# A decoder layer on eight cores: nine whole panels of the second FFN are split into halves

## The edit

Nine of the eleven panels of the second FFN that were whole are taken out of the list and so are split like the others. down2.10.0 and down2.10.1 stay whole, and so do all whole panels of earlier stages. The order of steps, the holds and the tables of late operations stay.

```diff
 WHOLE = {PANEL[s] for s in steps_of("""
-down2.1.0 down2.10.0 down2.10.1 down2.5.1 down2.6.0 down2.7.0 down2.8.0 out.0.1 out.1.1 out.2.1 own.ga1.2
-own.ga1.3 own.gs1.2 own.q1.2 own.z0.2 own.z1.0 own.z1.1 own.z1.3 ssm.0.0 ssm.0.1 ssm.1.0 ssm.1.1 ssm.5.0 ssm.6.0
-up2.0.1 up2.2.2 up2.5.1 up2.6.1
+down2.10.0 down2.10.1 out.0.1 out.1.1 out.2.1 own.ga1.2 own.ga1.3 own.gs1.2 own.q1.2 own.z0.2 own.z1.0 own.z1.1
+own.z1.3 ssm.0.0 ssm.0.1 ssm.1.0 ssm.1.1 ssm.5.0 ssm.6.0
 """)}
```

## What the kernel has to compute

```
x   = x + 1/2 * SwiGLU_1(RMSNorm(x))
h   = RMSNorm(x); p = h @ W_in
A   = Mamba-2 branch (conv, chunked scan, gated group norm)
B   = indexer -> top-k keys -> attention with ALiBi
x   = x + W_o( sigmoid(g_A) * (A @ W_pA) + sigmoid(g_B) * (B @ W_pB) )
x   = x + 1/2 * SwiGLU_2(RMSNorm(x))
out = RMSNorm(x)

def swiglu(x, w_gate, w_up, w_down):
    return (silu(x @ w_gate) * (x @ w_up)) @ w_down
```

## Baseline

| | us |
|---|---|
| three timed runs | 820.77, 804.85, 804.4 |
| their median | 804.85 |
| the profiled execution, its own time | 806.38 |
| its span on the slowest core (core 7) | 804.6 |
| spans of all cores | 798.6 to 804.6 |
| TensorE busy in the span | 791.4 |
| VectorE busy | 476.9 |
| ScalarE busy | 393.7 |
| GpSimd busy | 126.0 |
| moved by DMA | 127.54 MB |

### One profiled run, no edit

One profiled execution on the slowest core, in us unless ns is written; L12 is line 12 of the kernel. 1 busy time (PEld: TensorE's weight loads), 2 busy tenths in 40 slices (PEclk: granted clock), 3 DMA queues, 4 the chain that ended last, 5 costly groups with the idle time before them and its releaser, 6 DMA issues.

```text
span 804.6 us, 9616 instructions; the slowest of 8 cores (798.6 to 804.6 us)
## 1 busy us (share of the span) xinstructions
PE 791.4 (98%) x3616; PEld 621.4 (77%) x3616; DVE 476.9 (59%) x620; ACT 393.7 (49%) x523; POOL 126.0 (16%) x139
## 2 busy tenths in 40 slices
PE   8999999999999999999999999999999999999997
PEld 6688888888888888888886777777788786677774
DVE  2843333333333243333498798898876777769982
ACT  3632223232332232222445465778767586578873
POOL 3122112221222100000240122140030022000000
PEclk8999999999999999999999999999999999999998
DMA  8332332223222322232363357544623789999990
GB/s 213 133 117 93 105 96 89 80 103 104 85 96 72 115 79 96 94 99 88 131 187 127 106 183 226 194 131 152 213 80 131 240 284 313 335 323 343 320 340 26
DMA packets 35806, 127.54 MB, mean 159 GB/s; under 512 B 4192, under 2 KB 4512, under 8 KB 35760
## 3 DMA queue, kind: packets, MB, share of 16 engines
q1 hardware_dynamic: 35424, 126.80, 48.1%
q0 software_dynamic: 192, 0.11, 0.2%
q10 hardware_dynamic: 144, 0.02, 0.0%
HBM read 126.64 MB, written 0.26 MB: 158 GB/s over the span
## 4 chain that ended last, share of the span: by engine, by line
PE 92%; DMA 4%; DVE 1%; ACT 1%; issue 1%; SPq 1%; DVEq 0%; ACTq 0%
PE bank L1382 21%; PE bank L1383 21%; PE bank L1384 21%; PE bank L1413 6%; PE bank L1414 6%; PE bank L1410 5%; DMA raw<-w 4%; PE bank L1504 3%; PE bank L1546 1%; PE bank L1571 1%; PE bank L1578 1%; PE bank L1566 1%; PE bank L1528 1%; PE bank L1523 1%; DVE sqacc L1135 1%
## 5 line engine op out<-in xcount | busy, mean ns | idle before, releaser
L1002 DVE TENSOR_TENSOR wL<-raw,wH 128x1024 fp32r<-128x1024 f32 (+1 forms) x207 | 255.7, 1258 | 190.4 <-ACT wH L737 189.1
L737 ACT ACTIVATE wH<-raw 128x1024 fp32r<-128x1024 f32 (+1 forms) x212 | 214.3, 1039 | 68.3 <-PE bank L1384 57.1
L1382 PE MATMUL bank<-aH,wH 128*128 128x512 f32 (+1 forms) x568 | 226.2, 398 | 3.3 <-DVE aL L1127 3.0
L1383 PE MATMUL bank<-aL,wH 128*128 128x512 f32 (+1 forms) x568 | 222.1, 391 | 0.0
L1384 PE MATMUL bank<-aH,wL 128*128 128x512 f32 (+1 forms) x568 | 222.1, 391 | 0.0
L1382 PEld LDWEIGHTS bank<-aH,wH 128*128 128x128 f32 x568 | 107.7, 190 | 32.2 <-DVE aL L1127 4.7
L1383 PEld LDWEIGHTS bank<-aL,wH 128*128 128x128 f32 x568 | 107.7, 190 | 25.1 <-issue 1.4
L1384 PEld LDWEIGHTS bank<-aH,wL 128*128 128x128 f32 x568 | 107.6, 189 | 24.7
L1382 PE MATMUL bank<-hH,wH 128*128 128x512 f32 x176 | 69.8, 396 | 0.0
L1384 PE MATMUL bank<-hH,wL 128*128 128x512 f32 x176 | 69.8, 396 | 0.0
L1383 PE MATMUL bank<-hL,wH 128*128 128x512 f32 x176 | 69.8, 396 | 0.0
(11 more groups left out here) (268 smaller groups left out, 938.3 us busy)
## 6 DMA issues: line engine op xcount, KB each, us to landing
raw<-w SPq DMA_DIRECT2D x221, 512.0 KB, 5.7
raw<-w SPq DMA_DIRECT2D x16, 448.0 KB, 3.2
xT<-xT_in SPq DMA_DIRECT2D x4, 512.0 KB, 12.8
raw<-w SPq DMA_DIRECT2D x2, 444.0 KB, 3.3
raw<-w SPq DMA_DIRECT2D x1, 296.0 KB, 2.7
outT<-xsk SPq DMA_DIRECT2D x2, 128.0 KB, 1.8
convc<-convc POOLq DMA_DIRECT2D x1, 60.0 KB, 8.1
gains<-gains ACTq DMA_DIRECT2D x1, 16.0 KB, 6.0
```

Source lines behind the costliest of these rows:

```text
L737: A(wH[SPLIT_OF[p]][:, 0:WIDTH[p]], raw[SLOT_OF[p]][:, 0:WIDTH[p]], ACT.Copy).then_inc(hi_done, 1)
L1002: V.tensor_tensor(wL[SPLIT_OF[p]][:, 0:WIDTH[p]], raw[SLOT_OF[p]][:, 0:WIDTH[p]], wH[SPLIT_OF[p]][:, 0:WIDTH[p]].bitcast(F32), ALU.subtrac ...
L1382: mm(out, h, rh(b), start=first and b == 0, stop=False)
L1383: mm(out, h, rl_(b), start=False, stop=False)
```

## Measured

About level: a run takes 0.32% more time than it did.

The changed kernel is slower by 0.3%: a median of 806.62 us (nine runs, 805.58 to 807.63) against 804.39 (nine runs of the kernel before, beside them). The ratio is 1.0032, 95% interval 1.0021 to 1.0042, that is 1.7 to 3.4 us. The forecast was 806.0, 1.2 us above the median then known. A few executions of most kernels ran slowly on part of the chip, such as the one of 820.77 us of the kernel before; the ratios leave them out, the medians do not. In the executions that the profiler recorded the own times are 807.63 and 806.38, the spans 805.9 and 804.6.

A forecast was written before the change was run, and what follows sets the result against it. The prediction took down2.9.1's landing as the bound, tied after the change with VectorE's low halves: +0.3 us plus 1.0 idle gives 1.3, rounded to +1.2, so 806.0 us against the median 804.85; range 802.3 to 811.

The forecast's parts named there:

- What bounded the kernel before: Near the end: down2.9.1's landing at 786.87 and its split hold down2.9.0; 17.7 us from landing to end stay untouched.
- TensorE's 7.1 us: Nine split panels at 0.79 us less each on TensorE; covered by the wait for the landing, so costed at nothing.
- VectorE's sum: Low halves from up2.3.0 to down2.9.1: 63.1 us of work plus 1 us idle, against 55.1 and 8.7 before.
- The overlap of low halves: Successive low halves on VectorE overlap, 1.14 us per step instead of 1.22; without overlap 4.2 us more.
- The opening 1.1 us late: Start of the second FFN: up2.0.1's low half ahead of the residual addition makes the stage start about 1.1 us late.
- The clock: TensorE's gap ahead of down2.9.0 grows to about 1 us; half clock behind it costs 0 to 1.6 us, taken as 0.
- The start term: Start of VectorE's long run: up2.3.0's low half moves from 725.40 to about 726.4 us.
- VectorE and the landing tie: Near the end: VectorE's low halves end at 789.5 without idle time, where the landing holds them at 789.20; chance 0.62.
- TensorE with many short gaps "<- DVE wL": Sign of being right: TensorE shows many short waits for VectorE's low halves that it did not have before.
- VectorE falls behind: Slower rival, low halves from 726 on: kept idle time exceeds about 2 us; 807.2 to 813.9 us, chance 0.24.
- The two others: Gain comes through by earlier landings and VectorE, 800.9 to 803.4 us, chance 0.12; nothing changes at all, 804.85, chance 0.02.

The follow-up runs named there:

- e5: Changed kernel with VectorE writing only 64 of 1024 columns of the nine new low halves: 806.03 us, ratio 1.0007 to the kernel before.
- e8: Kernel before with four of the nine panels split (up2.2.2, up2.5.1, down2.5.1, down2.7.0): 804.68 us, ratio 0.9998.
- e12: Kernel before with up2.0.1 alone split: 808.14 us beside 807.04 for the kernel before on the same chip, ratio 1.0021.
- e7: Kernel before with four low halves (up2.6.2, up2.7.0, up2.8.0, up2.9.0) written twice on VectorE: 806.95 us, ratio 1.0026.
- e1: Changed kernel with up2.0.1 left whole, so eight panels split instead of nine: 806.55 us, ratio 1.0022 to the kernel before.
- e4: Kernel before with VectorE's low half of hidden unit 9 one step earlier, ahead of down2.9.1's: 805.13 us, ratio 1.0016.
- e11: Kernel before with four panels split (up2.2.2, up2.5.1, down2.5.1, down2.7.0) and hidden unit 9's low half one step earlier: 804.9 us, ratio 0.9995.
- e3: Changed kernel with VectorE's low half of hidden unit 9 one step earlier, ahead of down2.9.1's: 806.92 us, ratio 1.0026 to the kernel before.
- e6: Changed kernel with four low halves (up2.6.2, up2.7.0, up2.8.0, up2.9.0) written twice on VectorE: 811.77 us, ratio 1.0082 to the kernel before.
- e9: Changed kernel with six loads bringing only 512 of 1024 columns: 807.06 us, ratio 1.0023 to the kernel before.
- e10: Changed kernel with the nine new low halves 64 columns wide and six loads halved: 803.5 us, ratio 0.9978 to the kernel before.
- e2: Changed kernel with the nine new low halves written by GpSimd instead of VectorE: 819.28 us, ratio 1.0181 to the kernel before.

## Afterwards

### Why the prediction was right or wrong

- **What bounded the kernel before**: the landing of down2.9.1, then its halves. Right: 2.34 us from landing to low half on all eight cores, and back to that in e5 (seven cores) and e8 (six). But it held only half of the cores: ahead of down2.9.0 TensorE waited on cores 0, 3, 4 and 7, for 0.37, 1.50, 0.03 and 0.27 us, and on cores 1, 2, 5 and 6 not at all, as it was itself the later. The forecast read the slowest two. TensorE stood level with the landing, and e12 shows that a late TensorE passes straight through.
- **TensorE's 7.1 us cost and bring nothing.** Right for the change: e5 has them all and is as fast as the kernel before, e8 has four ninths of them and is too.
- **VectorE's sum**, 63.1 us of work and 1 us kept idle. Right: 62.91 and 1.0, a run of 63.87 us where 64.1 was forecast. The run is 63.85 to 63.89 us on all eight cores. The same sum for the kernel before was 1.2 us low: 55.1 us of work and 8.7 idle were reckoned, 56.3 and 7.5 are measured.
- **The overlap of low halves.** Right: six take 6.81 us in the chain after, 1.135 each, while the mean duration of one is 1.215. With no overlap the run would have been 4.2 us longer. The section of the Trainium skill that was weighed there points to a second one on the same page, VectorE: DVE Perf Modes, "Two Vector instructions with no wait between them": a held instruction starts only when every earlier one has finished, held meaning, in the main, that its operands start in another group of 32 partitions than those before it. By that section, which calls this a model, these low halves, alike in their partitions, may overlap, and the 1.135 agrees.
- **The opening 1.1 us late.** Right: 1.14.
- **The clock: the step that failed.** I put its price at the gap ahead of down2.9.0, 0 to 1.6 us, and took 0. It fell due at the opening. I saw the gap of 1.34 us there and the half clock behind it on core 7, added 1.1 us of delay, and never asked whether the gap would grow with it. It grew to 1.80, since the new low half puts the residual addition back by more than TensorE's turn ahead of the gap: from the addition to up2.0.0 there are 1.95 us (710.29 to 712.24), as before (708.25 to 710.21). The cores at half clock grew from two to six. From up2.0.0's start to VectorE's long run, cores without the drop take 13.6 us and cores with it 14.8 to 15.3, before and after; the mean rises by 1.74 - 1.14 = 0.6 us. The start term was forecast as +1.0 and was +1.74, and that is the whole difference of the two sums: +1.3 forecast, +2.04 measured at the end of the low halves, +2.07 at the end of the span. For core 7 itself, on which the forecast was worked out and whose clock fell before the change too, the term was right: from out.2.1 to the run it takes 21.20 us before and 22.14 after. What was missed is how many of the cores would have the drop. How often the clock falls from one execution to the next is known here from one profile of each kernel, so the 0.6 us are as uncertain as that count. The price at the gap ahead of down2.9.0, the place that was weighed, was rightly nothing: the gap grew to 0.7 us.
- **VectorE and the landing tie.** Wrong in kind, harmless in size: the landing was 1.85 us earlier in the mean than in the profiled execution of before, and VectorE later, so that 3.3 to 7.8 us lie between, where a tie would be 2.34. The earlier landing isn't shown to be of the change: ten experiments with all their loads, variants of either kernel, have it at 782.1 to 783.6 in the mean of the cores, beside 783.6 before and 781.8 after. One execution's landing was read as if it were exact.
- **TensorE with many short gaps "<- DVE wL".** Wrong in number: 1.0 us in three, as the waits of the kernel after on core 7 from 719 to 790 us show (waiter, releaser, total, times, longest):

```profile
PE bank L1412 <- DVE hS L1087: 1.1, 2, 0.5
PE bank L1412 <- DVE wL L1001: 1.0, 3, 0.7
...
PE bank L1503 <- ACT tm L790: 0.7, 2, 0.5
```

Together with the waits for the low halves of hidden units (L1087) TensorE waits 2.1 us for VectorE in five pieces, where the kernel before has no such wait until down2.9.0. That VectorE is late is read from its own idle time, 1.0 of 63.87 us, and only in small part from the waits of its customer.
- **The rivals.** "VectorE falls behind" from too much idle time did not come true; the time measured, 2.2 to 2.6 us over, lies at its lower edge, but by the start and not by waits. The two others did not occur.

### What to carry to other kernels

When an edit moves work from one engine to another, add up the receiving engine's whole run between two fixed marks and compare it with the idle time that it has; the end is the maximum of the engines' sums and the landing, and an engine's saving brings nothing as long as another stands level. Then look at what the edit puts ahead of a hand-over between stages: a microsecond there can move everything behind it, and cost more where TensorE's clock falls behind the gap. Read each bound on all cores: a wait that ends last on the slowest core may be level with another one on half of them. Idle time of an engine whose work comes round through two others is not all free to fill (e7: 4.6 us added, 2.1 through).

### What the runs showed of the hardware

The granted clock of TensorE behind the opening's gap differed between kernels whose gaps differ by a few tenths of a microsecond. With a gap of 1.33 to 1.35 us (before, e1, e4, e7, e8, e11) it fell to its lower level, 1.2 of 2.4 GHz, on 17 of 48 cores; with one of 1.61 to 1.81 us (after, e3, e5, e6, e9, e10, e12) on 48 of 56, and with one of 2.95 us (e2) on 8 of 8. What the engine did before differs too: up2.0.1's split changes the order just ahead of it, so the length of the gap isn't shown to be the cause by itself. What the lower level costs is seen in the windows of the kernel after, core 7 (length, TensorE, weight loads, VectorE, ScalarE and GpSimd busy, clock, DMA share, GB/s), where a matmul takes 0.43 us in place of 0.23:

```profile
714.00:716.00 2.00, 2.00 (x6) 1.59 (x5) 0.60 (x1) 2.00 (x3) 0.00 (x0) 0.50 0.93 326
```

The second thing that the runs showed is that low halves on VectorE and on GpSimd, each with two operands in SBUF, take turns: 2.37 and 1.21 us alone, 3.50 and 3.20 beside each other (e2).
